# The post-mixer activation x1 stored into the output and the feed-forward share added to it by accumulating DMA, with weight conversions dropped and moved

**Trace summary.** The page is one execution under the profiler, slowest core; times in us unless marked ns, Lnnn a source line. Parts: engine busy times, 40 slices in busy tenths (PEclk is TensorE's granted clock), DMA queues, the critical chain, the costliest instruction groups (busy, mean ns, idle before and its releaser), DMA issues.

```text
span 2545.1 us, 31660 instructions; the slowest of 8 cores (2529.3 to 2545.1 us)
## 1 busy us (share of the span) xinstructions
PE 2431.2 (96%) x11318; PEld 1101.8 (43%) x11546; DVE 1084.8 (43%) x1643; ACT 641.6 (25%) x1184; POOL 164.3 (6%) x312
## 2 busy tenths in 40 slices
PE   5999999999999999879999999999999999999995
PEld 1444444444444444334444444444444444444442
DVE  5445537445444442134235553574455454300213
ACT  2233334122222222131113333431222222111110
POOL 0000000000000001000000000000000000000000
PEclk9999999999999999989999999999999999999998
DMA  9879468999999987988864634655444444344762
GB/s 219 149 106 144 129 214 179 179 139 139 139 139 139 138 115 197 233 224 299 286 142 100 166 82 168 223 207 116 85 94 87 83 87 94 110 153 153 265 235 95
DMA packets 75193, 397.58 MB, mean 156 GB/s; under 512 B 8288, under 2 KB 10592, under 8 KB 45408
## 3 DMA queue, kind: packets, MB, share of 16 engines
q0 software_dynamic: 44800, 303.06, 58.0%
q1 hardware_dynamic: 30240, 92.50, 10.9%
HBM read 526.60 MB, written 71.30 MB: 235 GB/s over the span
## 4 chain that ended last, share of the span: by engine, by line
PE 84%; DMA 11%; DVE 2%; issue 2%; ACT 0%; SPq 0%; DVEq 0%; ACTq 0%; POOLq 0%
PE bank L419 81%; DMA unit<-wst_gu 6%; DMA tt<-xt 5%; DVE XG L454 1%; PE bank L428 1%; DVE unit L451 1%; PE bank L411 1%; PE bank L845 1%; PE bank L459 0%; DMA unit<-wst_in 0%; DMA F<-xt 0%; PE bank L541 0%; ACT tt L448 0%; DVE XG L451 0%; DVE F L454 0%
## 5 line engine op out<-in xcount | busy, mean ns | idle before, releaser
L419 PE MATMUL bank<-XG,unit 128*128 128x512 bf16 x7544 | 1674.8, 379 | 22.8 <-DVE unit L451 10.9
L419 PEld LDWEIGHTS bank<-XG,unit 128*128 128x128 bf16 x7696 | 752.3, 98 | 929.5 <-issue 29.2
L419 PE MATMUL bank<-F,unit 128*128 128x512 bf16 x3009 | 669.6, 381 | 21.1 <-ACT XG L445 17.6
L419 PEld LDWEIGHTS bank<-F,unit 128*128 128x128 bf16 x3072 | 301.5, 98 | 383.3 <-issue 23.4
L451 DVE TENSOR_TENSOR tt<-tt 128x512 f32<-128x512 f32 (+1 forms) x150 | 103.5, 692 | 544.6 <-ACT tt L448 541.8
L445 ACT ACTIVATE tt<-bank 128x512 f32<-128x512 f32 x228 | 136.3, 598 | 489.4 <-PE bank L419 489.3
L451 DVE TENSOR_TENSOR unit<-unit 128x1024 bf16<-128x1024 bf16 x304 | 196.4, 687 | 95.6 <-DMA unit<-wst_gu 85.3
L451 DVE TENSOR_TENSOR bank<-bank,tt 128x512 f32<-128x512 f32 x152 | 106.3, 699 | 294.8 <-PE bank L419 294.8
L448 ACT ACTIVATE tt<-bank 128x512 bf16<-128x512 f32 (+1 forms) x160 | 95.1, 596 | 505.4 <-PE bank L419 483.3
L451 DVE TENSOR_TENSOR F<-bank,tt 128x512 bf16<-128x512 f32 x138 | 95.2, 691 | 107.7 <-PE bank L419 87.1
L994 ACT ACTIVATE tt<-bank 128x512 f32<-128x512 f32 x114 | 68.1, 598 | 170.3 <-DVE bank L451 127.3
(11 more groups left out here) (68 smaller groups left out, 853.5 us busy)
## 6 DMA issues: line engine op xcount, KB each, us to landing
unit<-wst_gu POOLq DMA_DIRECT2D x88, 1024.0 KB, 11.7
unit<-wd_bf POOLq DMA_DIRECT2D x64, 1024.0 KB, 7.4
unit<-wst_in POOLq DMA_DIRECT2D x32, 1024.0 KB, 11.2
unit<-wo_bf POOLq DMA_DIRECT2D x32, 1024.0 KB, 6.4
unit<-wd_bf POOLq DMA_DIRECT2D x32, 768.0 KB, 6.9
wd_bf<-wst_dn POOLq DMA_DIRECT2D x32, 704.0 KB, 27.7
tt<-xt SPq DMA_DIRECT2D x64, 256.0 KB, 11.1
F<-x1d SPq DMA_DIRECT2D x32, 512.0 KB, 11.8
```

The costliest lines, as they stand in the source:

```text
L419: inst = e.matmul(out, lhsT=pairs[n][0], rhs=pairs[n][1], start=(start and n == 0), stop=(stop and n == nk - 1), skip_group_check=lax)
```

**Starting point.**

- measured time, median of 3 runs: 2549.85 us (2547.12 to 2975.85)
- the profiled execution's own time: 2546.85 us
- its span, slowest of 8 cores: 2545.1 us (2529.3 to 2545.1)
- TensorE matmul busy: 2431.2 us, 96%
- VectorE busy: 1084.8 us, 43%
- ScalarE busy: 641.6 us, 25%
- GpSimd busy: 164.3 us, 6%
- GpSimd's DMA queue: 303.06 MB, 58.0% of the 16 DMA engines' span
- the cores' hardware queue (SyncE): 92.50 MB, 10.9%

**Reference program.**

```python
def reference(x, ...):
    h = rms_norm(x, ln_mix_pre)
    gate_b, gate_c, u, v = jnp.split(h @ w_in, [1024, 2048, 3072], axis=-1)
    y_conv = per_head_rms(gate_b * short_conv_causal(gate_c * u, conv_w))
    y_pool = per_group_rms(pooled(v) @ pool_w) * pool_scale
    x = x + rms_norm(concat(y_conv, y_pool) @ w_out, ln_mix_post)      # this x is "x1"
    hf = rms_norm(x, ln_ffn_pre)
    ff = (silu(hf @ w_gate) * (hf @ w_up)) @ w_down
    return x + rms_norm(ff, ln_ffn_post)
```

**Modification.** x1 is stored into the output tensor and no longer into a scratch tensor, and it is not read back. `Tail` only scales on VectorE, and an accumulating DMA from GpSimd's queue adds each scaled block of 256 KB to the output in HBM. The six gate/up units are no longer converted in the first down projection of pass 0; pass 1 reads the float32 weights for them. Of the 32 conversions of `w_down`, four go behind the last steps of pass 0's input stage, and 28 are spread over the 38 groups of `gu_fast` (before: 32 over its first 32 groups).

```diff
-                if st[2] and st[1] < 2 * STD_P:
-                    src = gu_bf[st[1]]
-                    reads = [("gb", st[1])]
-                else:
-                    src = w_gu_d[st[1]]
+                src = w_gu_d[st[1]]
...
         def store_x1(par, n, where=0):
+            t = 2 * cur["p"] + par
             sem = ("xo", "xp")[where] + str(n)
-            P.dma("sp", lambda e: e.dma_start(out=x1d[par][:, 2 * n:2 * n + 2, :], in_=xs2(n, where)).then_inc(sems[sem], 16),
-                  sem, reads=Kx2(n, where), writes=[("x1d", par, n)])
-
-        def reload_x1(par, n):
-            P.dma("sp", lambda e: e.dma_start(out=xs2(n), in_=x1d[par][:, 2 * n:2 * n + 2, :]).then_inc(sems[f"xl{n}"], 16),
-                  f"xl{n}", reads=[("x1d", par, n)], writes=Kx2(n))
+            P.dma("sp", lambda e: e.dma_start(out=yT[t][:, 2 * n:2 * n + 2, :], in_=xs2(n, where)).then_inc(sems[sem], 16),
+                  sem, reads=Kx2(n, where), writes=[("y", t, 2 * n), ("y", t, 2 * n + 1)])
...
-            def scale(self, i):
-                p = self.t % 2
+            def item(self, i):
+                t = self.t
+                p = t % 2
                 stt(ffv(p, i), ffv(p, i), C_G3 + i, Tt[3][:], Kff(p, i) + [self.h], Kff(p, i))
-
-            def add(self, i):
-                n, t = i // 2, self.t
-                tt(xs(i), ffv(t % 2, i), xs(i), ALU.add, Kff(t % 2, i) + Kx(i), Kx(i))
-                self.left[n] = self.left.get(n, 0) + 1
-                if self.left[n] == 2:
-                    P.dma("sp", lambda e: e.dma_start(out=yT[t][:, 2 * n:2 * n + 2, :], in_=xs2(n)).then_inc(sems[f"o{n}"], 16),
-                          f"o{n}", reads=Kx2(n))
+                P.dma("pool", lambda e: e.dma_start(out=yT[t][:, i, :], in_=ffv(p, i), accum_op=ALU.add).then_inc(sems[f"o{i}"], 16),
+                      f"o{i}", reads=Kff(p, i), writes=[("y", t, i)])
...
+                for s_ in range(12, 16):
+                    hooks[("e", s_)] = lambda s_=s_: conv_dn(0, s_ - 12)
...
             def side_g(n):
-                if p == 0 and n < 32:
-                    conv_dn(n // 4, n % 4)
+                m0, m1 = (28 * n) // 38, (28 * (n + 1)) // 38
+                if p == 0 and m1 > m0:
+                    conv_dn(1 + m0 // 4, m0 % 4)
...
-                if c2 < 2 * STD_P:
-                    conv_gu(c2)
...
         tail.rs3()
-        tail.scale(0)
         for i in range(KC):
-            if i + 1 < KC:
-                tail.scale(i + 1)
-            tail.add(i)
+            tail.item(i)
```

More of the change, by code:

```diff
@@ L147, in build_program @@
     wd_bf = nc.dram_tensor("wd_bf", [8, 128, 11264], BF16, kind="Internal").ap()
-    gu_bf = nc.dram_tensor("gu_bf", [2 * STD_P, 128, 4096], BF16, kind="Internal").ap()
-    x1d = nc.dram_tensor("x1d", [2, 128, KC, TT], F32, kind="Internal").ap()
     pool_w_v = pool_w_d.rearrange("g (kc p) j -> p g kc j", p=128)
     sem_names = (list(ENGS) + [f"u{i}" for i in range(5)] + [f"xl{i}" for i in range(8)] + [f"xm{i}" for i in range(8)] + [f"xp{i}" for i in range(8)]
-                 + [f"xo{i}" for i in range(8)] + [f"o{i}" for i in range(8)] + ["misc", "pw", "xhl", "st4", "st5", "st6", "st9", "st7", "rs0", "rs1"]
+                 + [f"xo{i}" for i in range(8)] + [f"o{i}" for i in range(16)] + ["misc", "pw", "xhl", "st4", "st5", "st6", "st9", "st7", "rs0", "rs1"]
                  + [f"cv{i}" for i in range(4)])
@@ L397, in conv_dn @@
                     w_dn_d[c][:, i * 2816:(i + 1) * 2816].rearrange("p (a b) -> p a b", b=1408), ("wd", c, i))
-        def conv_gu(u):
-            convert(gu_bf[u].rearrange("p (a b) -> p a b", b=2048), w_gu_d[u].rearrange("p (a b) -> p a b", b=2048),
-                    ("gb", u))
         def mm_group(bank, lhs_fn, rhs_fn, ks, reads, c_lo=0, ncols=TT, start=True, stop=True, per_k_reads=None, lax=False):
@@ L510, in load_x @@
                   sem, writes=Kx2(n, where), after=after)
+        cur = {"p": 0}
         def store_x1(par, n, where=0):
+            t = 2 * cur["p"] + par
             sem = ("xo", "xp")[where] + str(n)
-            P.dma("sp", lambda e: e.dma_start(out=x1d[par][:, 2 * n:2 * n + 2, :], in_=xs2(n, where)).then_inc(sems[sem], 16),
-                  sem, reads=Kx2(n, where), writes=[("x1d", par, n)])
-        def reload_x1(par, n):
-            P.dma("sp", lambda e: e.dma_start(out=xs2(n), in_=x1d[par][:, 2 * n:2 * n + 2, :]).then_inc(sems[f"xl{n}"], 16),
-                  f"xl{n}", reads=[("x1d", par, n)], writes=Kx2(n))
+            P.dma("sp", lambda e: e.dma_start(out=yT[t][:, 2 * n:2 * n + 2, :], in_=xs2(n, where)).then_inc(sems[sem], 16),
+                  sem, reads=Kx2(n, where), writes=[("y", t, 2 * n), ("y", t, 2 * n + 1)])
         def load_chunk(t, kc, i):
@@ L1081, in __init__ @@
                 self.t, self.acc = t, acc
-                self.left = {}
             def rs3(self):
@@ L1086, in rs3 @@
                 self.acc.rsqrt(D, Tt[3], self.h)
-            def scale(self, i):
-                p = self.t % 2
+            def item(self, i):
+                t = self.t
+                p = t % 2
                 stt(ffv(p, i), ffv(p, i), C_G3 + i, Tt[3][:], Kff(p, i) + [self.h], Kff(p, i))
-            def add(self, i):
-                n, t = i // 2, self.t
-                tt(xs(i), ffv(t % 2, i), xs(i), ALU.add, Kff(t % 2, i) + Kx(i), Kx(i))
-                self.left[n] = self.left.get(n, 0) + 1
-                if self.left[n] == 2:
-                    P.dma("sp", lambda e: e.dma_start(out=yT[t][:, 2 * n:2 * n + 2, :], in_=xs2(n)).then_inc(sems[f"o{n}"], 16),
-                          f"o{n}", reads=Kx2(n))
+                P.dma("pool", lambda e: e.dma_start(out=yT[t][:, i, :], in_=ffv(p, i), accum_op=ALU.add).then_inc(sems[f"o{i}"], 16),
+                      f"o{i}", reads=Kff(p, i), writes=[("y", t, i)])
             def pair(self, a, b):
[L1101 to L1104, removed]
+                self.item(a)
+                self.item(b)
         TAIL_ORDER = [0, 8, 4, 1, 12, 9, 5, 13, 2, 10, 6, 14, 3, 11, 7, 15]
@@ L1133, in build_program @@
             te, to = 2 * p, 2 * p + 1
+            cur["p"] = p
             hooks = {}
@@ L1251, in side_d1 @@
                     tl0.rs3()
-                    for n in range(8):
-                        reload_x1(0, n)
                     return
@@ L1257, in side_d1 @@
                     tl0.pair(4 * c2 + 2, 4 * c2 + 3)
[L1258 to L1264, removed]
+                if c2 == 3 and p == 0:
+                    load_pw()
+                    for _ in range(4):
+                        nx_load()
                 if p == 0 and c2 >= 4:
@@ L1274, in build_program @@
         tail.rs3()
-        tail.scale(0)
         for i in range(KC):
-            if i + 1 < KC:
-                tail.scale(i + 1)
-            tail.add(i)
-        P.wait_all("sp", [(f"o{q}", P.dma_cnt[f"o{q}"]) for q in range(8)])
+            tail.item(i)
+        names = [f"o{q}" for q in range(16)] + [f"{x}{q}" for x in ("xo", "xp") for q in range(8)]
+        P.wait_all("sp", [(q, P.dma_cnt[q]) for q in names])
         @block.sync
```

**Effect.** The edit saved 1.2% of the run time.

The changed kernel takes 2517.9 to 2518.6 us, the kernel before 2547.1 to 2549.9 us; the ratio is 0.9881 with a 95% interval of 0.9853 to 0.9910, so about 30 us are gained. In the runs made beside the experiments the kernel before took 2541.4 to 2554.2 us. (Runs in which a die's cores were granted a lower clock, such as the 2975.85 us in the table of before, are left out throughout.) The profiled run has a span of 2517.0 us on its slowest core, and the eight cores lie between 2511.0 and 2517.0 us; before they lay between 2529.3 and 2545.1 us.

What follows compares the result with a forecast made beforehand. The prediction took TensorE, 96% busy, to bound the kernel. Its terms, -20 - 6 + 2 + 2 + 2, summed to -20 us, giving 2530 us, range 2505 to 2560 us.

Steps and rivals of the forecast that it cites:

- the price of TensorE's waits: Pass 0's down projections and fast gate/up: gains read from TensorE's idle time, 20 of 24 us and about 6 of 8.
- The hole: Between pass 0's two down projections: dropping the six gate/up conversions gains 20 of TensorE's 24 us idle time.
- The fast gate/up stage: DMA is full and TensorE idles 8 us in 140; conversions over 38 groups instead of 32 return about 6 us.
- Pass 1's float32 weights: Pass 1 reads six units per tile as float32, as pass 0 does at 2.2 us; adds 2 us.
- GpSimd's queue and the buffers that an accumulation holds: GpSimd's queue waits for VectorE and carries accumulating transfers, whose source buffers the next stage reuses; adds 2 us.
- The end: After the last product: VectorE's work falls by 10 us, accumulating 4 MB takes about 20 us; latency adds 2 us.
- The way to the other side: Accumulations several times slower add 30 us at the end, delay second down projections' weights: 2610 us; slower by over 2%: 0.09.

**Why the prediction was right in kind and wrong in its sizes.**

**Main cause.** The gain comes from a hole in TensorE's work inside pass 0's first down projection, and what closed it is dropping the six gate/up conversions there: dropped alone from the kernel before, they gave a ratio of 0.9911, about 23 of the 30 us, and the first three quarters of that down projection fell by 24.5 us, the median over the cores, to 114.2 us, the value of the fully changed kernel. The conversions took 41 of the 143 us of every DMA engine in that stage; chunks of x took 17.9 us to land instead of 6.1 us with the conversions dropped alone; ScalarE's squares of these chunks stood in order ahead of the copies that empty PSUM; and TensorE waited for such a copy once for 17.55 us and once for 6.33 us. The Trainium skill, page "DMA: Bandwidth & Descriptors", section "Issuing engines are not separate DMA queues", says that transfers started by different engines end up on the same 16 DMA engines and interleave there. The trace agrees: the chunks were issued by SyncE, the conversions by GpSimd, and the chunks slowed down about threefold.

The forecast was -20 us, 2530 us; measured were 2518 us, -30 us, well clear of the measurement's uncertainty and inside the range of 2505 to 2560 us.

**The step that failed** is the price of TensorE's waits: the prediction took a stage's loss to be the idle time that it saw in one stretch (20 us for the hole, 6 us for the fast gate/up stage), and the stages gave back 28.4 and 12.2 us. A second step failed the other way and hid part of this: the end was put at +2 us and cost +11.0 us. Term by term, on the slowest core:

- *The hole, forecast -20 us: -28.4 us.* The cause was named rightly, but the term was sized wrongly. The prediction counted TensorE's idle time, 24 us, and then only 20 of it. The hole was removed whole, and its idle time (17.55 + 6.33 us and some tenths) is about 4 us less than what it cost: behind the two waits 18 matmuls took about 450 ns instead of 219 ns, since the granted clock stood at 1.2 GHz, and such work is counted as busy. The trace had it: over 30 us with only 12.39 us busy the granted clock was 0.75. The place was off as well: the hole lay two thirds through the first down projection, not between the two.
- *The fast gate/up stage, forecast -6 us: -12.2 us* (8.5 us, median of the cores). The 8 us of idling were read in one stretch of 140 us, 760 to 900 us, and taken for the stage; the trace has further waits, at 742 us and from 910 to 923 us, and 3.4 us at the lower granted clock from 769 us on. Spreading the `w_down` conversions alone brought the stage to 449.6 us on every core, as in the changed kernel, from 456.1 to 461.8 us.
- *Pass 1's float32 weights, forecast +2 us: about +1 us* (-0.1 on the slowest core, +1.2 in the median over the cores; +2.7 with the conversions dropped alone). Right: pass 0 already ran this stage from float32 weights.
- *GpSimd's queue and the buffers that an accumulation holds, forecast +2 us: 0.* GpSimd waited 108 us for VectorE in all, but five buffers hold weights ahead of their use, and the stages beside these transfers kept their length to 0.1 us.
- *The end, forecast +2 us: +11.0 us.* This is the largest error of a single term. The prediction supposed that an accumulation moves its data twice and so takes twice a plain store's time, 20 us of the full engines; it took 29.1 us of each engine for 4.19 MB, against 10.3 us as plain stores, 2.8 times as long. Twice is nearly right for the typical packet: 178 ns in the median against 84 ns for a plain one of the same 2 KB. But the mean in the end is 224 ns, since 110 of its 2048 packets took more than 500 ns, and the full engines have to work through those as well. With engines full from the first block on, VectorE's saved additions, 10 us, are worth nothing. With the last tile alone added by VectorE and stored plainly, the changed kernel takes 2508.1 to 2509.1 us. The Trainium skill, page "Collectives: The Full Stack", section "The bandwidth ceiling: the fold count and why AG ≠ RS ≠ AR", explains the half rate of a ring's ReduceScatter, which adds in the DMA, by two source reads for each chunk; carried over to this transfer, as an estimate, that is a factor of 2. The median packet agrees; the measured 2.8 of the whole end is more, and decides.

The way to the other side that the prediction named, accumulations several times slower than plain stores that add 30 us at the end and hold up the weight loads behind them, was half true: 2.8 times. But it cost 11.0 us at the end, not 30; in the middle of the kernel the accumulations delayed no stage, and the accumulating DMA alone made the kernel before 11 us slower (ratio 1.0043).

The errors had opposite signs, and that the time lies as near to the forecast as it does is partly luck. The gains came to 40.6 us instead of 26, the costs to about 12.5 us (11.0 at the end, 1.4 at the start, which lies within the cores' scatter) instead of 6. With the end as before it would have been 2508 to 2509 us, near the lower edge of the range.

What stays open: the three parts measured alone add up to -0.91%, the whole gave -1.19%. The intervals allow both. Why some accumulating packets of the end take up to 2 us is open too.

**What to carry to other kernels.**

Price a hole by the length of its stage against the stage's work at the full clock, not by the idle time inside it; here the work behind the pauses ran at the lower granted clock (450 ns for a matmul of 219 ns) and counted as busy. When an engine in order serves both a background task and the copies that free another engine's buffers, a late DMA of the background task can stop the main work, so take other load off the DMA engines there first, whichever queue issues it. Here 48 accumulating transfers beside other work cost no stage any time, and the last 16, with nothing left to hide them, cost about 10 us: they were the wrong tool for the kernel's last stores.

**What the runs showed of the hardware that was not expected.**

- An accumulating transfer of float32 from SBUF onto HBM, in rows of 2 KB, occupied the DMA engines 2.8 times as long per byte as a plain store in rows of 4 KB (29.1 against 10.3 us for 4.19 MB). Its median packet took 178 ns, 2.1 times the 84 ns of a plain packet of 2 KB; the rest is slow packets of up to 2 us. A core's 16 engines, full, moved about 146 GB/s of it, where plain stores went at 168 GB/s, paced by VectorE, with the engines 41% occupied.
- A packet of the converting transfers from HBM to HBM (32 KB written) occupied an engine for 4.1 us in the mean, where a plain packet of 2 KB took 84 ns in the median; six such transfers of 1 MB were enough to make 256 KB loads on the other queue three times as slow.
- Once the waits are gone, the cores agree to 0.1 us in the stages concerned: 449.6 us in the fast gate/up stage of pass 0 and 114.2 us in the first three quarters of the down projection behind it, on all eight, where before they had 456.1 to 461.8 and 130.4 to 142.9 us. Stage lengths that differed from core to core for the same work went with waits for DMA here.
